# Recurrent blocks handed over bank by bank, with six sample slots in the first five blocks and three in the rest

### Which function is being tuned?

```python
def mla_sample(...):
    ckv_past = pool_ckv[layer_idx, page_table].reshape(db, -1, A_KV_LORA)
    sc_past = (einsum('bshc,btc->bhst', q_lat, ckv_past) + einsum('bshr,btr->bhst', q_pe, kpe_past)) * SM_SCALE
    ...
    o_lat = einsum('bhst,btc->bshc', p[..., :n_past], ckv_past) + ...

def hgrn2(...):
    def step(S, xs):
        qe_c, kd_c, v_c, dec_c = xs
        o_c = jnp.einsum('btha,bhav->bthv', qe_c, S)
        S = dec_c[..., None] * S + jnp.einsum('btha,bthv->bhav', kd_c, v_c)
        return S, o_c
    s_fin, o_inter = lax.scan(step, s0, ...)
```

### What was edited?

`after_hgrn` gives six slots to each of blocks 0 to 4 and three to each of blocks 5 to 15, where it gave four to each. The semaphore `state_mm` is raised after each of the two matmuls of a block and not after the second; VectorE waits for each bank ahead of its four chunks, and TensorE refills each bank once the four states that read it are made.

```diff
+        QUICK = 5
         def after_hgrn(m, part):
-            return 4 * m + part + 1
+            per, before = (6, 6 * m) if m < QUICK else (3, 6 * QUICK + 3 * (m - QUICK))
+            return before + per * (part + 1) // 4
...
-                        dve.wait_ge(S("state_mm"), m - 1)
+                        dve.wait_ge(S("state_mm"), ROWG * (m - 1))
                     dve.tensor_tensor(v_blk[m % 2][:], kdv[m % 3][:, 1:2, :].to_broadcast([P, CH_ROW, P]),
...
-                    dve.wait_ge(S("state_mm"), m + 1)
                     for c in range(CH_BLK):
+                        if c % CH_ROW == 0:
+                            dve.wait_ge(S("state_mm"), ROWG * m + c // CH_ROW + 1)
...
                     pe.wait_ge(S("v_blocks"), m + 1)
-                    if m:
-                        pe.wait_ge(S("state_step"), CH_BLK * m)
                     for k in range(ROWG):
+                        if m:
+                            pe.wait_ge(S("state_step"), CH_BLK * (m - 1) + CH_ROW * (k + 1))
                         rows = slice(k * RG, (k + 1) * RG)
-                        last = mm(bank[2 + k][:], kdv[m % 3][rows, 0, :], v_blk[m % 2][rows, :, :], start=True, stop=True)
-                    last.then_inc(S("state_mm"), 1)
+                        mm(bank[2 + k][:], kdv[m % 3][rows, 0, :], v_blk[m % 2][rows, :, :], start=True, stop=True).then_inc(S("state_mm"), 1)
```

### Where does the old version spend its time?

How to read it: one execution, slowest core, us unless ns; L and a number is a source line. 1 busy time by engine, 2 the same in 40 slices (tenths; PEclk the granted TensorE clock), 3 DMA queues, 4 the chain that set the end, 5 groups by cost and what they waited for, 6 DMA issues and landing times.

```text
span 2172.8 us, 42928 instructions
## 1 busy us (share of the span) xinstructions
PE 2063.2 (95%) x17277; PEld 1943.9 (89%) x17277; DVE 1548.7 (71%) x2554; ACT 952.4 (44%) x1561; POOL 122.1 (6%) x230
## 2 busy tenths in 40 slices
PE   8999999999776878999999999999999999999997
PEld 8999999998443447999999999999999999999997
DVE  7975986367654245998489799659866679965975
ACT  7542554354222334655245465325442246532543
POOL 0000000002134341000000000000000000000000
PEclk9999999999886799999999999999999999999998
DMA  4223323244799893222322323232232222322222
GB/s 170 97 86 103 105 88 107 88 126 135 209 264 284 242 253 112 88 98 95 119 88 87 118 78 108 90 104 99 86 109 92 92 98 78 107 90 104 100 86 81
DMA packets 105725, 258.92 MB, mean 119 GB/s; under 512 B 14897, under 2 KB 49730, under 8 KB 105474
## 3 DMA queue, kind: packets, MB, share of 16 engines
q1 hardware_dynamic: 94354, 224.63, 32.8%
q0 software_dynamic: 11184, 31.69, 5.1%
HBM read 251.10 MB, written 5.16 MB: 118 GB/s over the span
## 4 chain that ended last, share of the span: by engine, by line
PE 86%; DVE 5%; ACT 3%; DMA 2%; issue 2%; SPq 1%; DVEq 0%; ACTq 0%
PE banks L449 13%; PE banks L450 13%; PE banks L448 13%; PE banks L1989 13%; PE banks L1991 12%; PE banks L1990 12%; DMA sb_s_raw<-in_cache 2%; PE banks L2186 2%; PE banks L2201 1%; SPq L722 1%; PE banks L2413 1%; DVE sb_s_ring L1724 1%; PE banks L2285 1%; DVE sb_w_lo L375 0%; ACT sb_w_hi L371 0%
## 5 line engine op out<-in xcount | busy, mean ns | idle before, releaser
L344 ACT ACTIVATE sb_w_hi<-sb_raw 128x1024 fp32r<-128x1024 f32 (+2 forms) x203 | 180.8, 891 | 496.6 <-PE banks L450 477.6
L449 PE MATMUL banks<-sb_a_lo,sb_w_hi 128*128 128x260 f32 x1408 | 398.3, 283 | 0.0
L450 PE MATMUL banks<-sb_a_hi,sb_w_lo 128*128 128x260 f32 x1408 | 398.2, 283 | 0.0
L448 PE MATMUL banks<-sb_a_hi,sb_w_hi 128*128 128x260 f32 x1408 | 397.2, 282 | 0.0
L1989 PE MATMUL banks<-sb_sum_hi,sb_w_hi 128*128 128x260 f32 x1344 | 384.1, 286 | 11.5 <-ACT sb_kept L955 3.9
L1991 PE MATMUL banks<-sb_sum_hi,sb_w_lo 128*128 128x260 f32 x1344 | 379.2, 282 | 0.0
L1990 PE MATMUL banks<-sb_sum_lo,sb_w_hi 128*128 128x260 f32 x1344 | 378.8, 282 | 0.0
L351 DVE TENSOR_TENSOR sb_w_lo<-sb_raw,sb_w_hi 128x1024 fp32r<-128x1024 f32 (+2 forms) x203 | 205.8, 1014 | 155.1 <-ACT sb_w_hi L344 149.2
L1989 PE MATMUL banks<-sb_b_hi,sb_w_hi 128*128 128x260 f32 x1008 | 285.1, 283 | 2.9 <-DVE sb_b_lo L588 2.8
L1991 PE MATMUL banks<-sb_b_hi,sb_w_lo 128*128 128x260 f32 x1008 | 284.8, 283 | 0.0
L1990 PE MATMUL banks<-sb_b_lo,sb_w_hi 128*128 128x260 f32 x1008 | 284.7, 282 | 0.0
(11 more groups left out here) (345 smaller groups left out, 4131.7 us busy)
## 6 DMA issues: line engine op xcount, KB each, us to landing
sb_w_raw<-in_w_group SPq DMA_DIRECT2D x168, 512.0 KB, 3.6
sb_raw<-in_w SPq DMA_DIRECT2D x75, 512.0 KB, 3.2
sb_s_raw<-in_cache SPq DMA_DIRECT2D x256, 144.0 KB, 4.7
sb_raw<-in_w SPq DMA_DIRECT2D x64, 384.0 KB, 3.0
sb_v_raw<-in_cache POOLq DMA_DIRECT2D x192, 128.0 KB, 5.5
sb_raw<-in_w SPq DMA_DIRECT2D x64, 320.0 KB, 2.8
sb_v_raw<-in_cache SPq DMA_DIRECT2D x64, 128.0 KB, 6.3
sb_x<-in_x SPq DMA_DIRECT2D x4, 520.0 KB, 6.6
```

What stands on the lines that cost most here:

```text
L344: nc.scalar.activation(w_hi[slot][:, 0:w, :], raw[slot][:, 0:w, :], ACT.Copy).then_inc(S("w_hi_done"), 1)
L448: nc.tensor.matmul(out, wh, xh, start=first and t == 0, stop=False)
L449: nc.tensor.matmul(out, wh, xl, start=False, stop=False)
L450: mm = nc.tensor.matmul(out, wl, xh, start=False, stop=last and t == len(chunks) - 1)
```

### What were the times without the change?

| quantity | value |
| --- | --- |
| time, median of 3 runs | 2178.38 us (2169.85 to 2179.02) |
| time of the profiled execution | 2174.71 us |
| span of the profiled execution | 2172.8 us |
| PE, DVE, ACT, POOL busy | 2063.2, 1548.7, 952.4, 122.1 us |
| DMA, mean over the span | 119 GB/s |
| first and last state step of the blocks (start) | 531.7 and 653.2 us |
| first and last sample score matmul (start) | 538.1 and 808.7 us |

### Faster or slower?

The edit cost 0.8% of the run time.

The changed kernel took 2193.85 us (median of five runs, 2189.17 to 2198.31), the kernel before 2178.38 us (2169.85 to 2182.62): the ratio is 1.008, 95% interval [1.0061, 1.0099]. It is slower by 15.5 us, where 9 us less was forecast. The profiled execution, the slowest of the five, took 2198.31 us over a span of 2196.6 us.

What follows compares the result with a forecast made beforehand. In the recurrent blocks it took serial handovers to bind early and cache transfers from about 580 us. Handover 3 plus earlier value stream 7, less about 1 us of crowding, gave 9 us: 2169 us, range 2158 to 2178.

Steps and rivals of the forecast that it cites:

- The bank-wise handover: Recurrent blocks, last state to TensorE: one product left, not two, 0.6 us in each of the first five or six, some 3 us.
- The value stream: Early blocks: six slots bring score groups at about 5.7 us, not 7.1, so slot 23 comes some 7 us earlier.
- the same bytes remain at the same saturated rate: From slot 23 to the blocks' end: transfers stay saturated, so the 7 us are kept and passed on.
- The slower way that was named: Six slots stretch the first five blocks more than eleven lighter ones give back, transfers binding: about 2184 us; slower: 0.07.
- early crowding: Early in the blocks: a loss of about 1 us, taken off the sum of the two gains.

Runs made afterwards that it cites:

- the fastest kernels: Against the changed kernel: six slots rounded up in four blocks, then four, 2169.06 us (0.997); the same with VectorE one slot behind, 2169.64 us (0.9962).
- a kernel that had few such places: Six slots rounded up in four blocks, then four, with the handover; VectorE alone set one slot behind: 2169.64 us, against 2169.06 us without the shift.

### Why was the prediction wrong?

The main cause: the changed kernel was 15.5 us slower because its shares of six and three slots, divided over a block's four points and rounded down, put VectorE's slot steps (the maximum of a score group, the softmax factors) into the same block as the TensorE work they need, and behind that block's output. VectorE runs its instructions in the order of the program; it idled ahead of such a step with the first of the next block's outer products already there, and TensorE idled afterwards, waiting for the states. With VectorE's slots alone set back by one, and everything else as in the changed kernel, it took 2170.86 us in place of 2193.85 us (0.9986 and 1.008 of the kernel before, each timed beside it). With VectorE's slots alone set forward by one, the kernel before, with four slots a block and the old handover, took 2206.26 us in place of 2175.97 us (1.0131).

The Trainium skill's page "PSUM — Partial Sum Buffer", section "Engine vs sequencer instructions", says that the queues of ScalarE, VectorE and GpSimd are strictly first in, first out. The traces agree: in the changed kernel VectorE idled 2.73 us ahead of a maximum, with a bank of products ready for its next states.

Point by point:

- The bank-wise handover would be worth about 3 us, because TensorE would have one product left behind the last state and not two, half of 1.13 us. The size was right: with the handover alone and four slots a block the kernel took 2173.71 us, 0.14% below the kernel before. The working was not, so the size was luck: one bank's products by themselves take 1.12 us, as long as both together.
- The value stream would start some 7 us earlier, at 5.7 us a score group in place of 7.1. In the changed kernel it came 3.1 us earlier (572.14 against 575.20 us); with the same six and three slots rounded up it came 10.9 us earlier. The mechanism was there, and the waits hid most of it. The 7.1 us were read a little short: the row at 539.60 us that they start from is cut off by its window, and the first score matmul started at 538.1 us, which makes 7.4.
- From the value stream on, the forecast said, the same bytes remain at the same saturated rate, so that TensorE's order matters little and the gain is kept. This step failed. It took the transfers for the limit whatever the engines do. They were the limit only as long as blocks asked for enough: in the changed kernel the DMA share fell to 0.56 from 620 to 630 us (166 GB/s, before 267), and blocks took 8.3 us each with mostly three slots, against 7.8 us with four. The forecast read the slots as a number per block, and not as places in two engines' orders; VectorE's waits for TensorE in its slots, 23.7 us before and 50.5 us after, stood nowhere in its sum.
- Even with these waits down to 36.0 us, the gain was not kept: with the six and three slots rounded up the kernel took 2173.99 us, no less than with the handover alone. Its transfers ran at a share of 0.94 to 0.95 from 620 to 680 us. With six slots in four blocks and four in the rest, rounded up, they ran at 1.07 to 1.08, and the kernel took 2169.06 us with 34.6 us of such waits. That three slots a block ask for less than the transfers can bring is the likely cause; the difference of 4.9 us is small beside the runs' spread.
- The slower way that was named, six slots stretching the first five blocks with the transfers binding either way, was the wrong one for the most part. With only the sixes rounded down the kernel took 2177.7 us, about 4 us more than the 2173.99 us with both rounded up (the forecast's sum had 1 us for early crowding); with only the threes rounded down it took 2188.39 us, about 14 us more. And the transfers weren't binding.

What stays open: the changed kernel and the one with only its threes rounded down have eight places each where VectorE, through with a block's states, must wait for TensorE work behind that block's output, and differ by 5 us, so the count alone doesn't give the time. VectorE's waits in slots go the same way, 50.5 and 47.3 us. And the gain of the fastest kernels, 0.3 to 0.4%, is not split between the earlier value stream and the larger number of slots within the blocks.

### What carries over to other kernels?

When two engines weave the same background work between the steps of a serial chain, what counts is not how many background steps a chain step gets but where each engine meets them: an engine should ask for another's result only after it has given that engine everything it could. A change that only rescales a schedule moves every such meeting point, so list them for both orders and compare, before reasoning about rates; and set the consumer's order a step behind the producer's, which took 23 us off the changed kernel and cost nothing measurable in a kernel that had few such places. A stage that looks transfer-bound is so only while the engines keep asking, so check after the change that its DMA share is still full.

### What did the runs show of the hardware?

That one engine's order, moved by one slot, is worth 30 us of 2176 was not expected: VectorE was busy only 75.0 us of the 128 us of the blocks before.

One bank's products, issued by themselves, kept TensorE busy for 1.12 us (549.14 us, with the handover alone), and those of two banks, issued together, for 1.13 us (562.06 us, before), both at a granted clock of 1.00, the level of 2.4 GHz. So busy time grows when a pair is split, with no more work: in the blocks the outer products were busy 20.1 us before, 32.3 us with the handover alone, which was no slower, and 37.7 us in the changed kernel. That is most of the rise of TensorE's total from 2063.2 us to 2084.9 us for the same 17277 matmuls; the total says little of the waiting. The Trainium skill's page "Perfetto Trace Analysis" says at its head that matmul busy time is a bad metric for judging how close a kernel is to the roofline, because matmuls are pipelined. These traces agree: with the handover alone the total is 8.2 us higher than before (2071.4 us), and the time is no longer.

The granted clock of a whole execution hides what happens in the blocks: by the profiles' means it was 0.971 before and 0.967 after, in the blocks 0.86 and 0.82.
